# Attention steps of a two-layer block: the weighted sum of values moved between the two groups of weight transpositions

## The chip, the cores and the metric

The kernel runs on one core of one Trainium2 chip, in fp32. The metric is the device time of one execution in microseconds (us). Before the change it is 3046.45 us, the median of three runs (3044.72 to 3048.45).

## The reference, cut to what matters

The program is a long chain: two layers, each with three mixing branches, and then a second block with a convolution, a recurrence and routed experts. Only one branch of the two layers is touched, the differential attention, with 4 heads and 1024 tokens:

```
s = einsum('cbhqd,cbhkd->cbhqk', qblk, k)      # two score matrices, c = 0 and 1
p = softmax(s, axis=-1)
w = p[0] - lam * p[1]                          # the weights
o = einsum('bhqk,bhkv->bhqv', w, v)            # the weighted sum of values
o = rms_norm(o, norm_w) * (1.0 - lambda_init)
```

Afterwards `o` is gated, joined with the other branches and multiplied with `w_out`. The change computes the same numbers; only the order of work on one engine differs.

## The kernel before, in words

The attention is in `layer_attend` (line 820), called once for each layer. Its unit is a step: one head with one block of 128 queries, so 4 x 8 = 32 steps, in the order of `ATT_STEPS`. Each engine has its own program and goes through the step number g in a loop written out by hand; engines wait for each other by semaphores only, and each engine runs its program strictly in the order written. A step's work is spread over several turns of the loop (software pipelining): in turn g, TensorE (PE) computes the scores of step g, transposes the weights of step g-2, forms the weighted sum of step g-3 and turns the finished output of step g-6.

In one turn g the engines do the following, with the names that the text uses for it:

- PE, **scores** (line 979): the two score matrices of step g, each 128 x 1024, into two pairs of PSUM banks. They wait until both exponentials of step g-1 are done (line 976), since the banks are read by these.
- PE, **T0** and **T1** (`turn_weights`, line 966): the eight 128 x 128 transpositions of the weights of step g-2, in two groups of four. Both groups use the same PSUM bank, so T1 waits until ScalarE has copied T0's out, and the T0 of the next turn waits until T1's is copied (line 963).
- PE, filling work between T0 and T1, in some turns only: a **projection** for heads 2 and 3 (`project`, line 929; turns 0, 1, 3, 5, 7, 9, 11 and 13), or half an **output product** (`out_product`, line 951; turns 24 to 39).
- PE, **W** (line 1004): the weighted sum of step g-3, eight accumulating fp32 matmuls of 128 x 128 x 128, which the trace shows as 16. It waits for both copies of that step's transposed weights (done a turn ago) and for VectorE to have read the sum before (line 1090, early in the turn).
- PE, **Y** (line 1013): one transposition of the output of step g-6, into the same bank as T0 and T1, and so after T1's copy.
- ScalarE (ACT), in this order: copy of T0 (**copy 0**, line 1022), exponential of the first score matrix (**exp 0**, line 1028), copy of T1 (**copy 1**), exponential of the second (**exp 1**), the copy of Y (line 1048), and in filled turns the copies of the projection (lines 1058 and 94) or of the product.
- VectorE (DVE): the read of the sum (line 1090), the two row maxima (line 1095), which release the exponentials, the weights of step g-1 (line 1107), and the norm and gate of older steps.

In the text a turn that has a projection or an output product is called filled, the others empty. W is there in turns 3 to 34. Turns 4, 6, 8, 10, 12, 14 and 15 to 23 have W and are empty: 15 in each layer.

Of the kernel before, what the change touches and what calls it, by code (L numbers as in the profile page):

```python
# [21 lines left out]
P = 128  # L22
# [4 lines left out]
TT = SEQ // P  # L27
# [789 lines left out]
ATT_STEPS = [(h, i) for h in range(2) for i in range(TT)] + [(h, i) for i in range(TT) for h in range(2, 4)]  # L817


def layer_attend(nc, S, ctx, tag, scans, wqk_dram, w_out, x_tile, x_out, hT, vt, gt, qk01, small, y_dram, post_dram, K):  # L820

    N = len(ATT_STEPS)
# [11 lines left out]
    wT = tail["wT"].rearrange("p (a t n) -> p a t n", t=TT, n=P)  # L834
# [13 lines left out]
    ps_t, ps_o = tail["turned"][:, 0].rearrange("p (k n) -> p k n", n=P), tail["turned"][:, 1]  # L848
    s_s, s_m, s_e, s_w2, s_t2, s_wT, s_pv, s_y, s_yt, s_ye, s_c = (
        S("da_s"), S("da_m"), S("da_e"), S("da_w2"), S("da_t2"), S("da_wT"), S("da_pv"), S("da_y"),  # L850
        S("da_yt"), S("da_ye"), S("da_chain"))
    s_wqk, s_pj, s_rw, s_rc = [S("da_wqk0"), S("da_wqk1")], S("da_pj"), S("da_rw"), S("da_rc")
    s_pvr, s_oss, s_ors, s_pc = S("da_pvr"), S("da_oss"), S("da_ors"), S("da_pool")
# [10 lines left out]
    def product_at(g):  # L864

        n = g - (step_of[3, 0] + 7)
        return divmod(n, 2) if 0 <= n < 2 * TT else None

    PROJECT_AT = {max(2 * n - 1, 0): n for n in range(len(turns))}
# [4 lines left out]
    with nc.Block() as block:  # L874
        @block.sync
        def _(sp):
            scans.sync(sp)
            for j in range(2):
                for name in (("A2", "A3"), ("A1", "g3"))[j]:
                    scans.weights_free(sp, name)  # L880
                sp.dma_start(wqk[j], wqk_dram(j)).then_inc(s_wqk[j], 16)
            scans.states_free(sp)
            sp.dma_start(post, post_dram).then_inc(s_post, 16)
            scans.gates_free(sp)
            for n, kt in enumerate((0, 1, 6, 7)):
                sp.dma_start(yg[n], y_dram[kt]).then_inc(s_yg, 16)
            sp.wait_ge(s_pj, len(turns))
            for t in range(2):
                sp.dma_start(xt[:, t, :], x_tile(t)).then_inc(s_x[t], 16)
            for j in range(4):  # L890
                sp.dma_start(wo[:, 2 * j:2 * j + 2, :], w_out[:, 2 * j:2 * j + 2, :]).then_inc(s_wo[j], 16)
            for t in range(TT):
                sp.wait_ge(s_z2, t + 1)
                sp.dma_start(x_out(t), z[:, t % 2, :]).then_inc(s_out[t % 2], 16)
                if t + 2 < TT:
                    sp.dma_start(xt[:, t % 2, :], x_tile(t + 2)).then_inc(s_x[t % 2], 16)
            for j in range(2):
                sp.wait_ge(s_out[j], 16 * TT // 2)
            sp.wait_ge(s_post, 16)
# [17 lines left out]
        @block.tensor  # L917
        def _(pe):
            scans.tensor(pe)
            def project(n):  # L920
                h, wh, f = turns[n]
                if n == 0:
                    scans.projection_free(pe)
                if f == 0:
                    pe.wait_ge(s_wqk[wh], 16)
                if n >= 2:
                    pe.wait_ge(s_rw, n - 1)
                for k in range(KT):
                    last = nc.tensor.matmul(ps_r[n % 2], wqk[wh][:, k, (h - 2) * P:(h - 1) * P],
                                            hT[:, k, f * HALF:(f + 1) * HALF], start=(k == 0), stop=(k == KT - 1))  # L930
                last.then_inc(s_pj, 1)

            def out_product(t, f):
                pe.wait_ge(s_ye, step_of[3, t] + 1)
                if t == 0:
                    pe.wait_ge(s_rw, len(turns))
                    pe.wait_ge(s_yg, 64)
                if t:
                    pe.wait_ge(s_zc, 2 * t - 1 + f)
                    pe.wait_ge(s_sq, 2 * t - 1 + f)  # L940
                cols_ = slice(t * P, (t + 1) * P)
                for k in range(KT):
                    if t == 0 and f == 0 and k % 2 == 0:
                        pe.wait_ge(s_wo[k // 2], 16)
                    if k in (2, 3):
                        lhsT = y01[:, k - 2, cols_]
                    elif k in (4, 5):
                        lhsT = y23[:, t % 2, k - 4, :]
                    else:
                        lhsT = yg[k if k < 2 else k - 4][:, cols_]  # L950
                    last = nc.tensor.matmul(ps_r[f], lhsT, wo[:, k, f * HALF:(f + 1) * HALF],
                                            start=(k == 0), stop=(k == KT - 1))
                last.then_inc(s_z, 1)

            def turn_weights(a, part):
                if a == 0 and part == 0:
                    scans.turned_free(pe)
                if part == 0:
                    pe.wait_ge(s_w2, a + 1)
                    if a >= 5:  # L960
                        pe.wait_ge(s_ye, a - 4)
                if 2 * a + part:
                    pe.wait_ge(s_wT, 2 * a + part)
                for k in range(4):
                    kk = 4 * part + k
                    last = nc.tensor.transpose(ps_t[:, k, :], w[:, a % 2, kk * P:(kk + 1) * P], ident)
                last.then_inc(s_t2, 1)

            def scores(g, c):
                h, i = ATT_STEPS[g]  # L970
                if h >= 2 and c == 0:
                    pe.wait_ge(s_rc, len(turns))
                if g == 0 and c == 0:
                    scans.scores_free(pe)
                if g and c == 0:
                    pe.wait_ge(s_e, 2 * g)
                rows_ = slice(64 * c, 64 * c + 64)
                for f in range(2):
                    last = nc.tensor.matmul(ps_s[c][:, f * HALF:(f + 1) * HALF], queries(h)[rows_, i * P:(i + 1) * P],
                                            keys(h)[rows_, f * HALF:(f + 1) * HALF], start=True, stop=True)  # L980
                last.then_inc(s_s, 1)

            for g in range(END):
                if g < N:
                    scores(g, 0)
                    scores(g, 1)
                if 2 <= g <= N + 1:
                    turn_weights(g - 2, 0)
                if g == NORM_AT:
                    scans.norm_sum(pe)  # L990
                if g in PROJECT_AT:
                    project(PROJECT_AT[g])
                if product_at(g):
                    out_product(*product_at(g))
                if 2 <= g <= N + 1:
                    turn_weights(g - 2, 1)
                if 3 <= g <= N + 2:
                    a = g - 3
                    ha = ATT_STEPS[a][0]
                    pe.wait_ge(s_wT, 2 * a + 2)  # L1000
                    if a:
                        pe.wait_ge(s_pvr, a)
                    for k in range(TT):
                        last = nc.tensor.matmul(ps_o[:, 0:P], wT[:, a % 2, k, :], vt[:, k, ha * P:(ha + 1) * P],
                                                start=(k == 0), stop=(k == TT - 1))
                    last.then_inc(s_pv, 1)
                if 6 <= g < N + 6:
                    a = g - 6
                    pe.wait_ge(s_y, a + 1)
                    pe.wait_ge(s_wT, 2 * min(g - 1, N))  # L1010
                    if a:
                        pe.wait_ge(s_ye, a)
                    nc.tensor.transpose(ps_t[:, 0, :], y[:, a % 2, :], ident).then_inc(s_yt, 1)
# [1722 lines left out]
```

## Time and profile before

| | |
|---|---|
| median of three runs | 3046.45 us (3044.72 to 3048.45) |
| the profiled execution | 3046.14 us, of which the span from first to last instruction is 3044.3 us |
| PE busy | 2840.4 us, 93% of the span |
| PE weight loads busy | 1561.1 us, 51% |
| DVE busy | 1265.1 us, 42% |
| ACT busy | 848.2 us, 28% |
| POOL busy | 257.4 us, 8% |
| mean granted TensorE clock | 0.975 of full speed |
| W, each layer | 512 matmuls (32 steps), 275 ns each |

The busy times are averages over very different stages. The attention of the first layer begins at 562.9 us of the span and that of the second at 1488.1 us; they are alike. In the timeline view each row is a start time, a duration, an engine, a line, an operation with its output and inputs, and a count where equal instructions were merged; the bracket says how long the engine sat idle before it and whose instruction ended the wait. Matmuls overlap, so the duration of a merged row is from the first start to the last modelled end.

### The profile page before, as it was taken

The numbers are of one execution on the slowest core, as the hardware profiler recorded it, in microseconds if no ns is written. First come the engines' busy times: TensorE is split into PE (matmuls) and PEld (weight loads), VectorE is DVE, ScalarE is ACT, GpSimd is POOL, SyncE is SP. The second block draws the span as 40 slices with busy tenths as digits, with TensorE's granted clock in tenths as the row PEclk, the third lists the DMA queues.
The fourth block names the chain that finished last, engine by engine and source line by source line (L and its number), as shares of the span: only waits on it lengthen the run. The fifth ranks groups of instructions, "written<-read, shape, count | busy, mean of one in ns | idle before, by whom it ended". The sixth has DMA issues, their size and how long they took to land. (4 is left out here: it accounts for less than half of the span.)

```text
span 3044.3 us, 34624 instructions
## 1 busy us (share of the span) xinstructions
PE 2840.4 (93%) x14126; PEld 1561.1 (51%) x14126; DVE 1265.1 (42%) x1813; ACT 848.2 (28%) x1304; POOL 257.4 (8%) x379
## 2 busy tenths in 40 slices
PE   8999999898997999999898997999998999998978
PEld 4675865455553576775455553444454344433333
DVE  2253617567532152627577532897223011010134
ACT  1312214455421311214455422336003010010022
POOL 0000000001110000000001111540003000000030
PEclk9999999999998999999999998999997999999989
DMA  3111110101013011110101013122317999999951
GB/s 131 31 29 35 29 35 15 45 26 70 28 61 114 23 29 28 39 32 22 35 35 70 28 56 120 42 89 112 136 74 296 420 375 414 398 400 401 414 194 69
DMA packets 141038, 380.42 MB, mean 125 GB/s; under 512 B 10448, under 2 KB 82128, under 8 KB 116176
## 3 DMA queue, kind: packets, MB, share of 16 engines
q1 hardware_dynamic: 127056, 327.86, 28.9%
q0 software_dynamic: 6912, 25.17, 2.2%
q10 hardware_dynamic: 6912, 25.17, 2.0%
q8 instruction: 114, 1.87, 0.3%
q14 instruction: 44, 0.36, 0.0%
HBM read 327.83 MB, written 50.33 MB: 124 GB/s over the span
## 5 line engine op out<-in xcount | busy, mean ns | idle before, releaser
L2223 PE MATMUL ex_p<-arena,ex_xT 128*32 128x512 f32 (+2 forms) x1696 | 338.1, 595 | 13.7 <-DMA arena<-in_w 8.2
L2223 PEld LDWEIGHTS ex_p<-arena,ex_xT 128*32 128x32 f32 (+2 forms) x1696 | 120.1, 132 | 214.8 <-issue 208.9
L400 PE MATMUL v_gs_b<-v_hT,v_gs_w 128*128 128x512 f32 x512 | 225.1, 596 | 0.0
L400 PE MATMUL u_gs_b<-u_hT,u_gs_w 128*128 128x512 f32 x512 | 225.1, 596 | 0.0
L1443 PE MATMUL mx_p<-hT,arena 128*128 128x512 f32 x512 | 220.4, 592 | 0.0
L2300 DVE TENSOR_TENSOR ex_h<-ex_p,ex_s 128x512 f32<-128x512 f32 x24 | 26.9, 1119 | 362.5 <-ACT ex_s L2278 362.5
L2246 PE MATMUL ex_py<-arena,ex_hT 128*32 128x512 f32 (+2 forms) x848 | 169.5, 594 | 0.8 <-ACT ex_hT L2284 0.8
L1443 PEld LDWEIGHTS mx_p<-hT,arena 128*128 128x128 f32 x512 | 97.1, 190 | 121.5 <-issue 121.5
L400 PEld LDWEIGHTS u_gs_b<-u_hT,u_gs_w 128*128 128x128 f32 x512 | 95.7, 190 | 115.4 <-issue 112.5
L400 PEld LDWEIGHTS v_gs_b<-v_hT,v_gs_w 128*128 128x128 f32 x512 | 95.7, 190 | 115.4 <-issue 112.5
L1848 PE MATMUL ex_py<-arena 128*128 128x512 f32 x256 | 113.6, 602 | 4.7 <-PEq L2627 3.3
L396 PE MATMUL v_gs_b<-v_gs_w,v_hT 128*128 128x128 f32 x1024 | 117.5, 276 | 0.0
L396 PE MATMUL u_gs_b<-u_gs_w,u_hT 128*128 128x128 f32 x1024 | 117.5, 276 | 0.0
L1583 DVE SCALAR_TENSOR_TENSOR mx_pc<-arena,cols,mx_pc 128x1024 f32<-128x1024 f32 x90 | 116.1, 1290 | 3.1
L396 PEld LDWEIGHTS v_gs_b<-v_gs_w,v_hT 128*128 128x128 f32 x1024 | 115.4, 192 | 1.9 <-issue 0.9
L396 PEld LDWEIGHTS u_gs_b<-u_gs_w,u_hT 128*128 128x128 f32 x1024 | 115.4, 192 | 1.9 <-issue 0.9
L2503 PE MATMUL fn_pg<-arena 128*128 128x512 f32 x256 | 112.1, 597 | 0.0
L2246 PEld LDWEIGHTS ex_py<-arena,ex_hT 128*32 128x32 f32 (+2 forms) x848 | 58.7, 132 | 94.8 <-issue 93.8
L2278 ACT ACTIVATE ex_s<-ex_p 128x512 f32<-128x512 f32 x24 | 14.4, 599 | 329.5 <-PE ex_p L2223 329.5
L681 DVE COPY_PREDICATED u_gs_A<-consts,u_gs_p 128x1024 f32<-128x1024 int32 x56 | 72.0, 1311 | 75.8 <-PE u_gs_p L420 71.4
L681 DVE COPY_PREDICATED v_gs_A<-consts,v_gs_p 128x1024 f32<-128x1024 int32 x56 | 71.9, 1309 | 75.9 <-PE v_gs_p L420 71.4
L2306 DVE COPY ex_y<-ex_py 128x1024 f32<-128x1024 f32 x23 | 28.2, 1225 | 140.8 <-PE ex_py L2246 140.8
(510 smaller groups left out, 4487.8 us busy)
## 6 DMA issues: line engine op xcount, KB each, us to landing
arena<-in_w SPq DMA_DIRECT2D x192, 1024.0 KB, 19.4
u_gs_w<-in_w_in SPq DMA_DIRECT2D x24, 512.0 KB, 4.0
v_gs_w<-in_w_in SPq DMA_DIRECT2D x24, 512.0 KB, 4.0
slot_results<-ex_y ACTq DMA_DIRECT2D x24, 512.0 KB, 8.4
arena<-x_layers SPq DMA_DIRECT2D x16, 512.0 KB, 5.6
arena<-in_w_in SPq DMA_DIRECT2D x16, 512.0 KB, 3.9
slot_results<-zero_row SPq DMA_DIRECT2D x1, 8192.0 KB, 24.9
u_lf_x<-in_x SPq DMA_DIRECT2D x8, 512.0 KB, 9.3
```

Source lines behind the costliest of these rows:

```text
L396: last = nc.tensor.matmul(out[:, i * P:(i + 1) * P], hT[:, k, t * P:(t + 1) * P], wt[:, n % SCAN_RING, k, :], start=(k == 0), stop=(k == K ...
L400: last = nc.tensor.matmul(out[0:w, :], wt[:, n % SCAN_RING, k, 0:w], half(hT[:, k], f), start=(k == 0), stop=(k == KT - 1))
L681: V.copy_predicated(At[:, 2 * hp:2 * hp + 2, f * HALF:(f + 1) * HALF].rearrange("p h (i t) -> p h i t", t=P), mask.unsqueeze(1).unsqueeze( ...
L1443: last = nc.tensor.matmul(bank(b)[:], wt[:, i % 4, k, :], half(hT[:, k], f), start=(k == 0), stop=(k == KT - 1))
L1583: ins = nc.vector.scalar_tensor_tensor(acc, src, conv_col(tap, j), acc, ALU.mult, ALU.add)
L1848: last = nc.tensor.matmul(p_op[:, f * HALF:(f + 1) * HALF], y_of(k)[:, t * P:(t + 1) * P], w_out[:, k, f * HALF:(f + 1) * HALF], start=(k ...
L2223: last = nc.tensor.matmul(ps[c:c + width, :], xT[:, b % 2, k, c:c + width], w13(n, j, k), start=(k == 0), stop=(k == KT - 1))
L2246: last = nc.tensor.matmul(p_y[c:c + width, f * HALF:(f + 1) * HALF], hidT[:, b % 2, k, c:c + width], w2_(n, k, f), start=(k == 0), stop=(k ...
L2278: nc.scalar.activation(sil[:], p_1[:], ACT.Silu).then_inc(h_act, 1)
L2300: nc.vector.tensor_tensor(hid[:].rearrange("p (k c) -> p k c", k=FT), by_part(p_3[:], FT), by_part(sil[:], FT), ALU.mult).then_inc(h_mul, 1)
L2306: nc.vector.tensor_copy(ye[:, (b - 1) % 2], p_y[:]).then_inc(y_read, 1)
L2503: last = nc.tensor.matmul(p_g[t % 2][:, f * HALF:(f + 1) * HALF], xT[:, t % 2, k, :], wg[:, k, f * HALF:(f + 1) * HALF], start=(k == 0), s ...
```

## The change

The eight matmuls of W become a function, `weighted(a)`. In empty turns it is called before T1, in filled turns after T1 as before. No instruction is added or removed, no buffer or semaphore is changed, and the programs of the other engines stay as they are.

```diff
+            def weighted(a):
+                ha = ATT_STEPS[a][0]
+                pe.wait_ge(s_wT, 2 * a + 2)
+                if a:
+                    pe.wait_ge(s_pvr, a)
+                for k in range(TT):
+                    last = nc.tensor.matmul(ps_o[:, 0:P], wT[:, a % 2, k, :], vt[:, k, ha * P:(ha + 1) * P],
+                                            start=(k == 0), stop=(k == TT - 1))
+                last.then_inc(s_pv, 1)
...
+                filled = g in PROJECT_AT or product_at(g)
+                if 3 <= g <= N + 2 and not filled:
+                    weighted(g - 3)
                 if 2 <= g <= N + 1:
                     turn_weights(g - 2, 1)
-                if 3 <= g <= N + 2:
-                    a = g - 3
...
-                    last.then_inc(s_pv, 1)
+                if 3 <= g <= N + 2 and filled:
+                    weighted(g - 3)
```

## Rows read from the trace of the kernel before

**Rows 1.** Busy by stretch, turns 16 to 23: length; PE, PEld, DVE, ACT, POOL; clock
```profile
709.00:770.00 61.00, 50.66 (x295) 32.83 (x296) 45.72 (x103) 31.52 (x62) 7.76 (x20) 1.00 0.00 1
```
**Rows 2.** Line 1022 (ACT copies): ACT idle before them until, both layers: us, times
```profile
  PE u_gs_p L966: 134.4, 39
  PE v_gs_p L966: 134.2, 39
```
**Rows 3.** Timeline, first layer, turn 23 and the next scores: start, us, engine, line
```profile
754.04 0.67 PE L979 MATMUL u_gs_b<-u_gs_A 64*128 64x512 f32 x1 [0.55 <-ACT u_gs_X L1028]
...
754.43 0.34 DVE L1090 TENSOR_SCALAR u_gs_q<-u_gs_p,u_da_st 128x128 f32<-128x128 f32 x1
...
755.97 0.66 PE L966 MATMUL u_gs_p<-consts,u_gs_f 128*128 128x128 f32 x4
...
756.66 0.60 ACT L1022 ACTIVATE u_gs_v<-u_gs_p 128x512 f32<-128x512 f32 x1 [2.51 <-PE u_gs_p L966]
...
757.31 0.66 PE L966 MATMUL u_gs_p<-consts,u_gs_f 128*128 128x128 f32 x4 [0.69 <-ACT u_gs_v L1022]
...
757.48 1.11 ACT L1028 ACTIVATE u_gs_X<-u_gs_b,u_da_st 128x1024 f32<-128x1024 f32 x1 [0.22 <-DVE u_da_st L1096]
...
757.81 1.95 PE L1004 MATMUL u_gs_p<-u_da_v,u_gs_v 128*128 128x128 f32 x16
...
758.59 0.59 ACT L1022 ACTIVATE u_gs_v<-u_gs_p 128x512 f32<-128x512 f32 x1
...
759.06 1.11 ACT L1028 ACTIVATE u_gs_X<-u_gs_p,u_da_st 128x1024 f32<-128x1024 f32 x1
...
759.60 0.27 PE L1013 MATMUL u_gs_p<-consts,u_da_y 128*128 128x128 f32 x1
...
760.41 0.66 PE L979 MATMUL u_gs_b<-u_gs_A 64*128 64x512 f32 x1 [0.55 <-ACT u_gs_X L1028]
```
**Rows 4.** Timeline, turn 24 (filled with an output product): T0, product, T1, copy 1, exp 1
```profile
762.34 0.66 PE L966 MATMUL u_gs_p<-consts,u_gs_f 128*128 128x128 f32 x4
762.83 1.88 PE L951 MATMUL u_gs_p<-u_hT,u_gs_g 128*128 128x512 f32 x4
...
769.70 0.60 PE L966 MATMUL u_gs_p<-consts,u_gs_f 128*128 128x128 f32 x4
...
770.34 0.60 ACT L1022 ACTIVATE u_gs_v<-u_gs_p 128x512 f32<-128x512 f32 x1 [5.28 <-PE u_gs_p L966]
770.83 1.11 ACT L1028 ACTIVATE u_gs_X<-u_gs_p,u_da_st 128x1024 f32<-128x1024 f32 x1
```
**Rows 5.** Timeline, turn 4: scores, T1, exp 1
```profile
604.82 0.69 PE L979 MATMUL u_gs_b<-u_da_qk 64*128 64x512 f32 x1
...
608.33 0.66 PE L966 MATMUL u_gs_p<-consts,u_gs_f 128*128 128x128 f32 x4 [0.93 <-ACT u_gs_v L1022]
...
609.87 1.12 ACT L1028 ACTIVATE u_gs_X<-u_gs_p,u_da_st 128x1024 f32<-128x1024 f32 x1
```
**Rows 6.** Timeline, turn 14: scores, T1, exp 1, and the scores of turn 15
```profile
696.10 0.69 PE L979 MATMUL u_gs_b<-u_da_qk 64*128 64x512 f32 x1
...
700.14 0.66 PE L966 MATMUL u_gs_p<-consts,u_gs_f 128*128 128x128 f32 x4 [1.46 <-ACT u_gs_v L1022]
...
701.55 1.13 ACT L1028 ACTIVATE u_gs_X<-u_gs_p,u_da_st 128x1024 f32<-128x1024 f32 x1
...
702.82 0.69 PE L979 MATMUL u_gs_b<-u_da_qk 64*128 64x512 f32 x1
```
**Rows 7.** Timeline, turn 15's exp 1 and the scores of turn 16
```profile
708.10 1.11 ACT L1028 ACTIVATE u_gs_X<-u_gs_p,u_da_st 128x1024 f32<-128x1024 f32 x1
...
709.45 0.66 PE L979 MATMUL u_gs_b<-u_gs_A 64*128 64x512 f32 x1 [0.81 <-ACT u_gs_X L1028]
```
**Rows 8.** Timeline, turn 3 of the first layer: its first scores
```profile
591.07 1.22 PE L979 MATMUL u_gs_b<-u_da_qk 64*128 64x512 f32 x1 [3.44 <-ACT u_gs_X L1028]
```
**Rows 9.** Busy by stretch, turn 3 from its scores up to T0 (columns as in rows 1)
```profile
591.00:594.80 3.80, 3.73 (x9) 1.21 (x9) 3.79 (x2) 0.02 (x1) 0.00 (x0) 0.50 0.00 0
```

More of the change, by code:

```diff
@@ L994, in _ @@
                     out_product(*product_at(g))
+                filled = g in PROJECT_AT or product_at(g)
+                if 3 <= g <= N + 2 and not filled:
+                    weighted(g - 3)
                 if 2 <= g <= N + 1:
                     turn_weights(g - 2, 1)
-                if 3 <= g <= N + 2:
-                    a = g - 3
[L999 to L1005, printed above, removed]
-                    last.then_inc(s_pv, 1)
+                if 3 <= g <= N + 2 and filled:
+                    weighted(g - 3)
                 if 6 <= g < N + 6:
```

## The prediction

> **What bounds the kernel now.** The page's busy shares come first: over the whole span PE is busy 93%, so the kernel looks like a PE kernel. The busy view of the stretch that the change touches says otherwise: in 61.00 us PE is busy 50.66, DVE 45.72, ACT 31.52 [rows 1]. No engine is full there, so the turns are bound by a round of waits, and a round has to be read from the timeline, one turn at a time. Both layers can be read from one: ACT's idle time in front of the copies, ended by the transpositions, is 134.4 us in the first and 134.2 in the second [rows 2].
>
> Take turn 23, in us after its scores begin at 754.04 [rows 3]. T0 starts at 1.93, and its copy at 2.62. T1 starts at 3.27, after 0.69 of idle time that ended with the copy: this is the gap into which the change puts W. Exp 0 starts at 3.44, released by DVE. Copy 1 starts at 4.55, with no idle time of ACT before it: it comes in order behind exp 0, while T1, having started at 3.27, is long done. Exp 1 follows at 5.02, and the next scores at 6.37, after PE sat idle for 0.55 until exp 1 was done. The round is therefore scores, row maximum, exp 0, copy 1, exp 1, next scores. T1 is not on it, nor is W, which runs from 3.77 while copy 1 and exp 1 go on; the gap before T1 costs nothing. From 709.45 [rows 7] to 760.41 [rows 3] this turn stands 8 times, 50.96 / 8 = 6.37 us each.
>
> **The change, part by part.** Nothing is added or removed; W moves in front of T1 in 15 turns of each layer. T1 is thereby moved behind W, and with it everything that waits for T1: copy 1, and, ACT being in order, exp 1 behind it, and the next scores behind exp 1.
>
> *W at its new place waits for nothing.* The copies that it reads are a turn old, and the read of the sum before starts at 754.43 and lasts 0.34 [rows 3], over at 0.73, long before T0 ends. It then follows T0 as the output product does in turn 24, 762.83 - 762.34 = 0.49 after T0's start [rows 4]: at 1.93 + 0.49 = 2.42.
>
> *T1 behind W.* From W's first matmul to the first thing behind it is 759.60 - 757.81 = 1.79, since Y waits for nothing else [rows 3]. T1 starts at 2.42 + 1.79 = 4.21. Copy 0, over at 2.62 + 0.60 = 3.22, no longer holds it.
>
> *Copy 1.* Where T1 follows matmuls without a gap, copy 1 starts 770.34 - 769.70 = 0.64 after it [rows 4]: at 4.85. From there to exp 1 it is 770.83 - 770.34 = 0.49 where ACT had waited for T1 [rows 4]: 5.34. From exp 1 to the next scores stays 760.41 - 759.06 = 1.35: 6.69. So the turn goes from 6.37 to 6.69, 0.32 longer. The gap of 0.69 is filled, but it comes back in front of Y and of the next scores.
>
> *Each kind of empty turn.* The new exp 1 is at 5.34 in all of them, unless exp 0 holds it longer; the loss is 5.34 less the old place, where that is positive.
> - Turns 16 to 23: 8 x 0.32 = 2.56.
> - Turns 4 and 6: exp 1 is at 609.87 - 604.82 = 5.05 now [rows 5]: 2 x 0.29 = 0.58.
> - Turn 15: 708.10 [rows 7] - 702.82 [rows 6] = 5.28: 0.06.
> - Turns 8, 10, 12 and 14: ACT starts late, being busy with the copies of a projection, and exp 1 is at 701.55 - 696.10 = 5.45 [rows 6]: nothing, with 0.11 to spare.
>
> That is 3.20 for one layer and 6.4 for two. The sum is made against the profiled execution, 3046.14 us, which is 0.31 below the median of the runs: 3052.54 against that execution, 3052.85 against the median. I forecast 3052.8.
>
> *What else moves.* Y also waits for copy 1. It had that for nothing; now it starts only once copy 1 is over, near 4.85 + 0.59 = 5.44 and a little, against 5.56 now [rows 3]. Behind it on PE stand only the next scores, which wait until 6.69: free. Its copy on ACT stands behind exp 1, as before. DVE gets the sum of W earlier and reads it in the next turn all the same. Filled turns are left as they are and are bound by PE's own order. No DMA, and nothing on SP or POOL, is moved.
>
> *Both ends.* T0 alone takes 0.66 and T1 behind a product 0.60 [rows 3, 4]. If W could follow T0 by as much earlier, each loss falls by 0.06: 8 x 0.26 + 2 x 0.23 = 2.54, 5.1 for two layers. If copy 1 needs what copy 0 needs after a lone T0, 756.66 - 755.97 = 0.69 [rows 3], each grows by 0.05: 8 x 0.37 + 2 x 0.34 + 0.11 = 3.75, 7.5 for two; turns 8 to 14 still spare 0.06. I take the middle, as T0 keeps its place behind the scores and T1 gets one behind a dense run of matmuls, as in turn 24. A gain is excluded as long as the round is the one above, for no member of it gets shorter.
>
> *A rule against the trace.* The 16 matmuls of W here stand 1.79 / 16 = 0.112 us apart [rows 3]. The Trainium skill ("TensorE: Matmul & The Clock Gate", section "Back-to-back issue gap") gives a sustained spacing of about 81 ns for pairs of weight load and matmul with 128 columns. By that figure W would be an estimated 1.30 us, exp 1 would again be held by exp 0 alone, and the sum would be zero. The row is of the same instructions and decides.
>
> **Rivals.**
> - *W is shorter between the transpositions, no change.* The loss is gone if W takes 1.79 - 0.32 = 1.47 or less, since T1 is then ready when exp 0 ends. The sentence of the skill on 81 ns speaks for it. Against it: W runs without a wait inside already and takes 1.79 [rows 3]. Time: 3046.4.
> - *Faster: the round is PE's order, not exp 1.* If what sets the next scores were the sum of PE's work and gaps, each empty turn would shorten by its gap before T1: 9 x 0.69 + 2 x 0.93 + 4 x 1.46 = 13.9 for a layer [rows 3, 5, 6], 27.8 for two: 3018.6. It decides once the scores no longer wait for exp 1. For it: PE is the busiest engine, and all these gaps do vanish. Against it: PE sits idle 0.55 in front of the scores, until exp 1 is done [rows 3]; less work before that only lengthens this wait.
> - *Much slower: the clock falls.* In turn 3, after PE had been idle for 3.44 [rows 8], the granted clock is 0.50, 1.2 GHz, and the scores keep PE busy for 3.73 [rows 9] where turn 23 has T0 after 1.93 [rows 3]. If turns 16 to 23 fell to it, PE's part of the round would at most double, as an estimate, from 4.85 to 9.70, and the turn be 9.70 + 0.49 + 1.35 = 11.54, 5.17 more, 83 us for 16: 3129. Against it: the clock is 1.00, 2.4 GHz, all through this stretch [rows 1], and no single gap of PE grows beyond about 1 (in front of the new Y some 0.7, behind it 0.9), under the 1.46 that turn 14 has [rows 6].
>
> **How the numbers follow.** Forecast 0.84, W shorter 0.06, faster 0.06, clock 0.04. A measurement of this kernel can tell about 0.2%, 6.1 us, from no change; the line is at 3052.5. The forecast lies on it: its ends are 3051.5 and 3054.0, and I give 0.55 of it to the slower side. Slower: 0.84 x 0.55 + 0.04 = 0.50. Within 0.2%: 0.84 x 0.45 + 0.06 = 0.44. Faster: 0.06. The range is the forecast's ends widened by what the median of a few runs may move, 1.9 us, half the spread of the three: 3049.5 to 3056. The rivals lie outside of it and hold 0.16.
>
> **What would show it right or wrong.** Right: in turns 16 to 23 W starts 0.49 after T0, T1 at 4.21 with no idle time before it, copy 1 at 4.85 with about 0.3 of idle time of ACT before it, ended by PE line 966, and the turns are 6.69 long; turns 4 and 6 grow by 0.29, turns 8 to 14 by nothing, and filled turns stay. Wrong: turns of 6.37 or less would mean that T1 is still in time, or that the round was misread; a growth beyond 0.4, or one in filled turns, a wait that I haven't seen; a granted clock below 1.00 there, the third rival.

## The result and the profile after

The changed kernel takes 3054.75 us (median of 8 runs, 3051.34 to 3056.24), the kernel before, beside it, 3046.24 us (8 runs, 3043.4 to 3048.47): a ratio of 1.0024, 95% interval 1.0015 to 1.0033, 7.3 us slower by the ratio (4.6 to 10.1). The forecast was 3052.8 with a range of 3049.5 to 3056. A second comparison, told below, gave 1.0025 (1.0015 to 1.0036).

The timeline of the changed kernel, first layer, turn 23 and the scores behind it, answers to [rows 3]. The lines have moved: scores are line 989 now, W 975, the copies 1027, the exponentials 1033, Y 1018; T0 and T1 are still 966.

```profile
754.77 0.66 PE L989 MATMUL u_gs_b<-u_gs_A 64*128 64x512 f32 x1 [0.84 <-ACT u_gs_X L1033]
...
756.70 0.66 PE L966 MATMUL u_gs_p<-consts,u_gs_f 128*128 128x128 f32 x4
...
757.19 1.95 PE L975 MATMUL u_gs_p<-u_da_v,u_gs_v 128*128 128x128 f32 x16
757.39 0.60 ACT L1027 ACTIVATE u_gs_v<-u_gs_p 128x512 f32<-128x512 f32 x1 [2.50 <-PE u_gs_p L966]
...
758.21 1.12 ACT L1033 ACTIVATE u_gs_X<-u_gs_b,u_da_st 128x1024 f32<-128x1024 f32 x1 [0.22 <-DVE u_da_st L1101]
758.98 0.60 PE L966 MATMUL u_gs_p<-consts,u_gs_f 128*128 128x128 f32 x4
...
759.22 0.19 ACT L1033 ACTIVATION_READ_ACCUMULATOR u_gs_X<-u_gs_b,u_da_st 128x1 f32 x1
...
759.62 0.60 ACT L1027 ACTIVATE u_gs_v<-u_gs_p 128x512 f32<-128x512 f32 x1 [0.20 <-PE u_gs_p L966]
...
760.11 1.11 ACT L1033 ACTIVATE u_gs_X<-u_gs_p,u_da_st 128x1024 f32<-128x1024 f32 x1
760.31 0.30 PE L1018 MATMUL u_gs_p<-consts,u_da_y 128*128 128x128 f32 x1 [0.73 <-issue]
...
761.45 0.66 PE L989 MATMUL u_gs_b<-u_gs_A 64*128 64x512 f32 x1 [0.84 <-ACT u_gs_X L1033]
```

What to see, after the scores at 754.77: T1 at 4.21 has no idle time in front of it any more, so the gap of 0.69 is gone. In its place copy 1, at 4.85, now has a bracket: ACT waited 0.20 for T1, for which it had no wait in this turn before. Exp 1 is at 5.34, the next scores at 6.68, and the gap is back twice, 0.73 in front of Y and 0.84 in front of the scores. ("issue" means that the view names no releaser; Y starts 0.09 after copy 1 ends, at 760.22, and the program makes it wait for that copy.)

The stretch of [rows 1], 709 to 770, is longer than its label says: turn 23 ends at 760.41, and the rest is most of turn 24, which is filled. The busy view of turns 16 to 23 alone (length; PE, PEld, DVE, ACT, POOL; clock), first before the change and then after, shows a stretch 2.46 longer for the same work, at full clock:

```profile
709.45:760.41 50.96, 41.07 (x264) 28.25 (x265) 39.81 (x90) 29.16 (x57) 6.21 (x16) 1.00 0.00 1
...
708.03:761.45 53.42, 40.83 (x264) 28.61 (x265) 39.92 (x91) 30.03 (x57) 6.21 (x17) 1.00 0.01 1
```

The whole difference of the attention lies between the scores of turn 4 and those of turn 24. Before it was 760.41 [rows 3] - 604.82 [rows 5] = 155.59 in the first layer, and in the second, by these two rows of the kernel before, 155.61:

```profile
1529.94 0.69 PE L979 MATMUL v_gs_b<-v_da_qk 64*128 64x512 f32 x1
...
1685.55 0.66 PE L979 MATMUL v_gs_b<-v_gs_A 64*128 64x512 f32 x1 [0.55 <-ACT v_gs_X L1028]
```

In the changed kernel it is 761.45 - 602.64 = 158.81 and 158.82:

```profile
602.64 0.69 PE L989 MATMUL u_gs_b<-u_da_qk 64*128 64x512 f32 x1
...
1530.75 0.69 PE L989 MATMUL v_gs_b<-v_da_qk 64*128 64x512 f32 x1
...
1689.57 0.66 PE L989 MATMUL v_gs_b<-v_gs_A 64*128 64x512 f32 x1 [0.84 <-ACT v_gs_X L1033]
```

That is 3.22 + 3.21 = 6.43 us more. By kind, from the starts of the scores in both timelines, first layer:

| turns | before | after | forecast after |
|---|---|---|---|
| 16 to 23, each | 6.37 | 6.68 | 6.69 |
| 4 and 6, each | 6.31 | 6.59 | 0.29 more |
| 15 | 6.63 | 6.83 | 6.69 |
| 8, 10, 12, 14, each | 6.72 | 6.72 | no more |
| 24 to 30 (filled), each | 11.76 | 11.76 | no more |

### The profile page after: what moved, and what is told of

It reads as the page before. It is cut to its first block and busy times, and to the rows that moved or that the text cites. A ratio compares the mean times of both kernels' runs of the same rounds, so it can differ in the third digit from the quotient of the medians.

```text
span 3051.2 us, 34624 instructions
## 1 busy us (share of the span) xinstructions
PE 2838.5 (93%) x14126; PEld 1563.1 (51%) x14126; DVE 1266.7 (42%) x1813; ACT 850.0 (28%) x1304; POOL 258.5 (8%) x379
```

## The experiments

The theory: T1, pushed behind W, became later than the end of exp 0; copy 1, exp 1 and the next scores follow it. Its main rival: PE's own order sets the turn.

**Six of eight pairs of matmuls in front of T1.** The same kernel but for where W is cut:

```diff
-            def weighted(a):
+            def weighted(a, lo=0, hi=TT):
...
-                for k in range(TT):
+                for k in range(lo, hi):
...
+                early = 6
                 if 3 <= g <= N + 2 and not filled:
-                    weighted(g - 3)
+                    weighted(g - 3, 0, early)
...
-                if 3 <= g <= N + 2 and filled:
-                    weighted(g - 3)
+                if 3 <= g <= N + 2:
+                    weighted(g - 3, 0 if filled else early, TT)
```

> The changed kernel, but in empty turns only 6 of the 8 matmul pairs of W (12 of the 16 matmuls that the trace shows) stand before T1, the last two behind it. Theory (T1 is pushed past the end of exp 0, so copy 1 and exp 1 come late): T1 starts at 2.42 + 12 x 0.112 = 3.76 after the scores, its copy could start at 3.76 + 0.64 = 4.40, and ACT is not free of exp 0 before 4.55. So nothing is late: turns 16 to 23 are 6.37 long as before the change, turns 4 and 6 6.30, turn 15 6.63, and the whole kernel is the time before (within 1 us on the trace's turns). Rival A (the turn is PE's order of work): the gap of 0.69 before T1 is filled, so the turn falls to about 5.7. Rival B (any matmul between T0 and T1 is paid in full, by T1's delay): T1 is 0.49 later than before, so the turn is about 6.86, longer than with all of W there.

Measured: 3044.65 us (10 runs) beside 3045.66 of the kernel before (23 runs), ratio 0.9997 (0.9988 to 1.0006). Its turn 23 in the timeline (copies are line 1030 here, scores 991):

```profile
751.69 0.66 PE L991 MATMUL u_gs_b<-u_gs_A 64*128 64x512 f32 x1 [0.84 <-ACT u_gs_X L1036]
...
755.45 0.60 PE L966 MATMUL u_gs_p<-consts,u_gs_f 128*128 128x128 f32 x4
...
756.23 0.59 ACT L1030 ACTIVATE u_gs_v<-u_gs_p 128x512 f32<-128x512 f32 x1
...
758.06 0.66 PE L991 MATMUL u_gs_b<-u_gs_A 64*128 64x512 f32 x1 [0.84 <-ACT u_gs_X L1036]
```

T1 starts at 3.76, 0.49 later than before the change and without a gap, and yet copy 1 is at 4.54 and the turn is 6.37 long, as before; turns 4 to 23 take 155.61 and 155.60 in the two layers. So filling the gap brings nothing, and neither is T1's delay paid as such: rivals A and B both fall.

**Seven pairs.** The same with `early = 7`.

> As the run with six, but seven of the eight matmul pairs of W before T1. Theory: T1 at 2.42 + 14 x 0.112 = 3.99, copy 1 at 4.63, 0.08 behind the end of exp 0, and another 0.02 from there to exp 1 as in the changed kernel: turns 16 to 23 are 6.47 long, turns 4 and 6 6.38, turn 15 6.63. So the step from six to seven costs 0.10, where one from seven to eight costs 0.21. Rival A: still about 5.7, one pair more makes no difference. Rival B: 0.22 longer than with six.

Measured: one run, 3049.86 us. Turn 23:

```profile
752.21 0.66 PE L991 MATMUL u_gs_b<-u_gs_A 64*128 64x512 f32 x1 [0.84 <-ACT u_gs_X L1036]
...
756.19 0.60 PE L966 MATMUL u_gs_p<-consts,u_gs_f 128*128 128x128 f32 x4
...
756.83 0.60 ACT L1030 ACTIVATE u_gs_v<-u_gs_p 128x512 f32<-128x512 f32 x1
...
758.66 0.66 PE L991 MATMUL u_gs_b<-u_gs_A 64*128 64x512 f32 x1 [0.84 <-ACT u_gs_X L1036]
```

T1 at 3.98, copy 1 at 4.62, the turn 6.45. Six, seven and eight pairs give 6.37, 6.46 and 6.68 a turn: a knee where T1 plus 0.64 passes the end of exp 0, with the 0.22 of the eighth pair paid in full beyond it. A single time of the whole kernel would not have shown this: the span of the profiled execution is 3048.0 with seven pairs and 3047.7 with six, though the attention with six pairs is no longer than before the change, where the span is 3044.3.

**Y in a bank of its own.** Y leaves the bank of T0 and T1 in turns 6 to 23, so that it no longer waits for copy 1:

```diff
+    y_at = lambda g: ps_t[:, 0, :] if g >= 24 else ps_r[min(g // 2, 7) % 2][:, 0:P]
...
-                    pe.wait_ge(s_wT, 2 * min(g - 1, N))
+                    if g >= 24:
+                        pe.wait_ge(s_wT, 2 * min(g - 1, N))
+                    else:
+                        pe.wait_ge(s_rw, min(g // 2 + 1, len(turns)))
...
-                    nc.tensor.transpose(ps_t[:, 0, :], y[:, a % 2, :], ident).then_inc(s_yt, 1)
+                    nc.tensor.transpose(y_at(g), y[:, a % 2, :], ident).then_inc(s_yt, 1)
```

(The copy of Y reads `y_at(g)`, and projections from the sixth on wait until the Y in their bank is copied.)

> The changed kernel with only Y's place changed (in turns 6 to 23 in the bank of the last finished projection), ACT's order as it is. Theory: Y's new wait for copy 1 cost nothing, so Y starts right behind T1, near 4.65 in place of 5.54, and the turns stay at 6.68. Rival: Y's wait in front of the next scores is part of what lengthened the turn, and the turns fall by up to 0.3.

Measured: one run, 3055.47 us. Timeline of turn 23, whose scores start at 755.90 (scores are line 992, T1 969, Y 1024):

```profile
760.11 0.60 PE L969 MATMUL u_gs_p<-consts,u_gs_f 128*128 128x128 f32 x4
...
760.54 0.27 PE L1024 MATMUL u_gs_p<-consts,u_da_y 128*128 128x128 f32 x1
...
762.58 0.66 PE L992 MATMUL u_gs_b<-u_gs_A 64*128 64x512 f32 x1 [1.76 <-ACT u_gs_X L1039]
```

Y follows T1 at once, and the turn is still 6.68: the two gaps of the changed kernel have become one of 1.76. Y's wait cost nothing.

**Exp 1 in front of copy 1, W before T1.** Y as above, and on ACT:

```diff
-                for c in range(2):
-                    if 2 <= g <= N + 1:
-                        weights_out(g - 2, c)
-                    if g < N:
-                        exponentials(g, c)
+                if 2 <= g <= N + 1:
+                    weights_out(g - 2, 0)
+                if g < N:
+                    exponentials(g, 0)
+                    exponentials(g, 1)
+                if 2 <= g <= N + 1:
+                    weights_out(g - 2, 1)
```

> The changed kernel (W before T1 in empty turns), with ACT's order changed in every turn to copy 0, exp 0, exp 1, copy 1, so that exp 1 no longer stands behind copy 1. So that Y needn't wait for the later copy 1 in front of the next scores, Y goes, in turns 6 to 23, into the bank of the last finished projection. Theory: T1 and copy 1 leave the round. Exp 1 follows exp 0 or the second maximum, at about 4.76 after the scores in turns 16 to 23, and the next scores 1.35 later: turns of 6.11 (6.68 in the changed kernel, 6.37 before it), turns 8 to 14 about 6.34 (6.72 in both), 4 and 6 about 6.0, 15 about 6.35; filled turns of product 11.63 to 11.76. In all about 11 us below the time before the change, 18 below the changed kernel. Rival A (PE's order): W before T1 fills the gap, turns near 5.7. Rival C (T1's delay is not what lengthened the turn): the turns stay near 6.68.

Measured: 3033.3 us (6 runs) beside 3045.66, ratio 0.9965 (0.9953 to 0.9977), 10.7 us below the kernel before by the ratio: faster than both kernels. Timeline of turn 23 (copies are line 1033, exponentials 1039):

```profile
747.16 0.66 PE L992 MATMUL u_gs_b<-u_gs_A 64*128 64x512 f32 x1 [1.19 <-ACT u_gs_X L1039]
...
750.60 1.11 ACT L1039 ACTIVATE u_gs_X<-u_gs_b,u_da_st 128x1024 f32<-128x1024 f32 x1 [0.22 <-DVE u_da_st L1109]
...
751.73 0.15 DVE L1109 TENSOR_SCALAR u_da_st<-u_da_st 128x1 f32<-128x1 f32 x1
...
751.92 1.11 ACT L1039 ACTIVATE u_gs_X<-u_gs_p,u_da_st 128x1024 f32<-128x1024 f32 x1
...
753.02 0.59 ACT L1033 ACTIVATE u_gs_v<-u_gs_p 128x512 f32<-128x512 f32 x1
...
753.27 0.66 PE L992 MATMUL u_gs_b<-u_gs_A 64*128 64x512 f32 x1 [1.19 <-ACT u_gs_X L1039]
```

Exp 1 is at 4.76 and the turn 6.11, as forecast, with W where the change put it. So W before T1 is harmless here once nothing on the round stands behind T1. Exp 0 ends at 751.71, and exp 1 follows the second row maximum, whose last instruction ends at 751.88: that one now holds exp 1, which is why the turn falls by 0.26 and not by all of the 0.47 between copy 1 and exp 1. Two kinds of turn missed the expectation: turns 8 to 14 are 6.23 for about 6.34, and turn 15 is 6.86 for about 6.35.

**The same with W behind T1 everywhere.**

> The same order on ACT and the same place for Y, but with W behind T1 in all turns, as before the change. Theory: with copy 1 out of the round the place of W doesn't matter, since PE's work (scores 1.93, T0, T1, W and Y, together about 5) is shorter than the round of 6.11 in both: the same turns as the run with W before T1, within 0.03 each, and the same whole time within 1 us. Rival A (PE's order sets the turn): longer than the run with W before T1 by the gap, 0.69 in each of turns 16 to 23 and 0.9 to 1.5 in 4 to 14, some 27 us in all.

Measured: 3039.81 us (11 runs) beside 3045.66, ratio 0.9982 (0.9973 to 0.9991). Turns 16 to 23 are 6.11 in both, as the theory has it. Turns 8 to 14 are not the same, against my expectation: 6.52 with W behind T1, 6.23 with W before it. Timeline of turn 14 with W behind T1 (scores are line 982, Y 1019):

```profile
692.35 0.69 PE L982 MATMUL u_gs_b<-u_da_qk 64*128 64x512 f32 x1
...
696.39 0.66 PE L969 MATMUL u_gs_p<-consts,u_gs_f 128*128 128x128 f32 x4 [1.46 <-ACT u_gs_v L1028]
...
698.67 0.27 PE L1019 MATMUL u_gs_p<-consts,u_da_y 128*128 128x128 f32 x1
...
698.87 0.69 PE L982 MATMUL u_gs_b<-u_da_qk 64*128 64x512 f32 x1
```

and with W before T1:

```profile
691.34 0.69 PE L992 MATMUL u_gs_b<-u_da_qk 64*128 64x512 f32 x1
...
697.57 0.69 PE L992 MATMUL u_gs_b<-u_da_qk 64*128 64x512 f32 x1 [1.32 <-ACT u_gs_X L1039]
```

In the first the scores follow Y without idle time: there PE's order, with the gap of 1.46 in it, has become the bound, and filling that gap is worth 0.29 a turn. Turn 15 gives one of the four back, 6.86 with W before T1 against 6.56, as DVE, which rotates the last projection first, reaches its maxima later there. For turns 4 to 23 it comes to 151.17 against 152.04, 0.87 a layer. The medians lie 6.5 us apart, where 1 was expected; the intervals of the two ratios just overlap. Of the 6.7 us between the two profiled executions, 5.6 lie behind the second layer's last scores (1271.0 against 1276.6 us), where both programs do the same work in the same order; whether the medians differ by more than the 1.7 us of these turns stays open.

**Only ACT's order, Y in the shared bank.**

> The changed kernel with only ACT's order changed (copy 0, exp 0, exp 1, copy 1), Y in the bank of T1 as it is. Theory: exp 1 is at 4.76, as with Y elsewhere, but copy 1 comes at 5.87 and ends at 6.46; Y waits for it and stands in front of the next scores, which start near 6.7. So turns 16 to 23 are about 6.7, as long as in the changed kernel, with Y and not exp 1 as the releaser; filled turns are shortened as before to 11.71. Rival: only exp 1 counts, and the turns are 6.11.

Measured: one run, 3071.86 us beside 3046.47 of the kernel before, far above the expectation. Timeline of turn 16's end:

```profile
722.40 0.59 ACT L1027 ACTIVATE u_gs_v<-u_gs_p 128x512 f32<-128x512 f32 x1
...
723.09 0.30 PE L1018 MATMUL u_gs_p<-consts,u_da_y 128*128 128x128 f32 x1 [1.77 <-issue]
...
723.32 0.80 PE L989 MATMUL u_gs_b<-u_gs_A 64*128 64x512 f32 x1
```

The forecast wait is there: the scores stand behind Y, Y behind copy 1, and most of turns 16 to 23 are 6.81. But turn 17 of the first layer is 8.18, and the filled turns 7, 9, 11 and 13 of both layers are 13.35 in place of 11.71: these eight are 13 of the 25 us above the kernel before. The busy view by stretch shows the clock behind it, as the number behind POOL's count. The rows are turn 16, turn 17 from its scores to T0, most of that stretch, and a part of turn 9:

```profile
716.51:723.32 6.81, 5.04 (x34) 3.49 (x33) 4.79 (x12) 3.86 (x7) 0.67 (x2) 1.00 0.00 1
723.32:726.60 3.28, 3.28 (x9) 1.03 (x8) 0.52 (x2) 0.37 (x1) 0.78 (x2) 0.57 0.00 0
724.00:726.60 2.60, 2.60 (x8) 0.64 (x4) 0.00 (x0) 0.00 (x0) 0.27 (x1) 0.50 0.00 0
649.00:652.00 3.00, 3.00 (x11) 1.35 (x8) 1.94 (x6) 0.00 (x0) 0.78 (x2) 0.50 0.03 5
```

After PE's gap of 1.77 and the single Y, the scores of turn 17 ran at a granted clock of 0.57 on average, most of them at 0.50, the lower of the two levels, and took 3.32 to T0, where turn 23 of the kernel before takes 1.93 [rows 3]. This is the third rival of the prediction, in another kernel than the one that it was feared for.

**The read of the sum, done earlier.** One DVE instruction moved from the head of turn 15 to the end of turn 14:

```diff
-                if 4 <= g <= N + 3:
+                if 4 <= g <= N + 3 and g != 15:
+                    read_sum(g - 4)
...
+                if g == 14:
+                    read_sum(11)
                 if g in TURN_AT:
```

> The changed kernel, with one DVE instruction moved: the read of the weighted sum that stands at the head of turn 15 (line 1095 there) is done at the end of turn 14, before the rotation of the last projection. In the changed kernel W of turn 15 starts at 2.50 after the scores, 0.08 later than in the other empty turns, and T1 at 4.35, 0.14 later, and the turn is 6.83. Theory: W waits there for this read, which DVE reaches late in that turn; with the read done earlier W starts at 2.42, T1 at 4.21, exp 1 at 5.34, and turn 15 is 6.69, all other turns as in the changed kernel. Rival: the wait is for something else (the copies of T1, or the start of the 16 matmuls after a change of tile), and turn 15 stays at 6.83.

Measured: one run, 3051.05 us. Turn 15 of the changed kernel, from its scores on (DVE's read is line 1095):

```profile
701.20 0.69 PE L989 MATMUL u_gs_b<-u_da_qk 64*128 64x512 f32 x1 [0.75 <-ACT u_gs_X L1033]
...
703.20 0.34 DVE L1095 TENSOR_SCALAR u_gs_q<-u_gs_p,u_da_st 128x128 f32<-128x128 f32 x1
...
703.70 2.02 PE L975 MATMUL u_gs_p<-u_da_v,u_gs_v 128*128 128x128 f32 x16
...
706.68 1.11 ACT L1033 ACTIVATE u_gs_X<-u_gs_p,u_da_st 128x1024 f32<-128x1024 f32 x1
```

and with the read moved:

```profile
701.19 0.69 PE L989 MATMUL u_gs_b<-u_da_qk 64*128 64x512 f32 x1 [0.75 <-ACT u_gs_X L1033]
...
703.61 1.95 PE L975 MATMUL u_gs_p<-u_da_v,u_gs_v 128*128 128x128 f32 x16
...
706.52 1.11 ACT L1033 ACTIVATE u_gs_X<-u_gs_p,u_da_st 128x1024 f32<-128x1024 f32 x1
...
707.87 0.66 PE L989 MATMUL u_gs_b<-u_gs_A 64*128 64x512 f32 x1 [0.84 <-ACT u_gs_X L1033]
```

W goes from 2.50 to 2.42, exp 1 from 5.48 to 5.33, and turn 15 from 6.83 to 6.68. W did wait for this read.

**The changed kernel once more.**

> The changed kernel unaltered, against the kernel before, for a closer ratio. Theory: the whole difference is the turns 4 to 23 of both layers, 6.43 in the profiled executions, a ratio of 1.0021. Rival: another 2 us are added outside of the attention, and the ratio is 1.0028.

Measured: 3052.87 us (8 runs) beside 3046.47 (13 runs), 1.0025 (1.0015 to 1.0036). The interval holds both, 1.0021 and 1.0028, so this doesn't decide. Turns 4 to 23 take 158.82 in both layers again. In the profiled executions the stretch behind the second layer's last scores, which is almost all code that no run here changes, takes 1271.0 to 1282.4 us, 1276.4 before the change, 1279.3 and 1276.4 in the two executions of the changed kernel; that varies by more than what is at issue.

## Why the prediction was right

- *The round.* Scores, row maximum, exp 0, copy 1, exp 1, next scores was the right reading: with exp 1 taken out from behind copy 1 the turn falls to 6.11, and with T1 kept early enough nothing happens. The idle time of PE before T1, the largest in the turn, was not on the round. The busy times that I quoted as those of these turns, PE 50.66 in 61.00 us, reach into the filled turn 24; turns 16 to 23 alone have 41.07 in 50.96, 81% in place of 83%, and the conclusion that no engine is full stands.
- *The new round.* W at 2.42, T1 at 4.21, copy 1 at 4.85, exp 1 at 5.34: all as worked out from turn 24's durations; 6.68 for 6.69 is 8 x 0.01 off. The lower and upper ends, 0.06 and 0.05 around it, were not needed. Copy 1 waits 0.20 for T1 and not the 0.3 that I named, since after exp 0 ACT still reads out that exponential's sum, until 759.41.
- *W at its new place waits for nothing.* This step failed in one turn of each layer. I took the place of DVE's read from turn 23 and let it stand for all. In turn 15 DVE is late, as it rotates the last projection first, W waits, and the loss is 0.20 in place of 0.06: 0.3 us of the 6.4. That the sum still comes out at 6.43 is in this part luck: the 0.01 less in each of turns 16 to 23, and as much in turns 4 and 6, offsets most of it.
- *Turns 8 to 14 lose nothing*, with 0.11 to spare: so it was. *Y is free*: so it was, shown by moving it.
- *The rivals.* W was not shorter between the transpositions: T1 still comes 1.79 behind it. The faster rival fell with six pairs: the gap filled, nothing gained. The clock stayed at 1.00.
- *The size.* The forecast sum was 6.4, the turns show 6.43, the runs 7.3 (4.6 to 10.1). The difference between the turns and the medians, some 2 us in the first comparison and none in the second, is not resolved. For the same reason the first median, 3054.75, lies beyond the forecast's own upper end of 3054.0, and inside the range only by the 1.9 that was added for the spread of the runs; the second, 3052.87, is on the forecast.

## What to carry to other kernels

Before filling an engine's idle gap, find out who waits for the work that stands behind the gap: here filling it made the copy of the transpositions ready later than the end of the exponential behind which ACT had done it, and what W put in beyond that knee was paid in every such turn. The slack of that follower (here 0.64 + T1 against the end of exp 0) says how much may be put in, and six of eight pairs were free. To gain, shorten the round itself: taking copy 1 out from in front of exp 1 won 0.26 a turn in turns 16 to 23, and only then did moving W in front of T1 win anything, 0.29 in each of turns 8 to 14.

## What the runs showed that was not expected

The clock fell after gaps that looked harmless. In the run with Y in the shared bank PE sat idle and then did one transposition, Y, before the next scores. Where that gap was 1.82 to 1.97 us (at the end of turns 6, 8, 10, 12 and 14), the granted clock fell to 0.50 in the following turn in nine of ten cases; where it was 1.77, in one of sixteen (turn 17 of the first layer, 8.18 us long), while the turns beside it, with the same gap, stayed at 1.00 and 6.81. With Y in a bank of its own, done ahead of the gap, gaps of 1.67 to 1.80 in front of the scores stood 14 times in each layer, and the clock stayed at 1.00. In the kernel before, turn 14's gap of 1.46 [rows 6] never slowed what followed. What decides whether the clock falls after such a gap is not shown: the length of the gap and the place of Y were not changed apart from each other.
